# Modulation vectors by one multiply-and-sum per 128 outputs on VectorE instead of chains and column sums

## The diff under test

The host lays the modulation weights out with outputs as rows. A unit is still 256 outputs and 1 MB, but an output now sits on a partition and its 1024 weights along the columns. SiLU(c) is needed as a row on every partition: GpSimd loads `c` broadcast to 128 partitions, ScalarE applies SiLU to 128x1024, and one instruction of VectorE per 128 outputs multiplies the weights with that row, in place, and sums along the columns into one column of `mcol`. The column sums on TensorE and their waits go, as do the column of ones and the row of `c` in the parameter tile. Other stages use the memory of `c_row`, so one row of it is kept in DRAM, written once, and read back twice, each time ahead of the next group of units.

```diff
-    mraw = place("mraw", [P, 2, KC, 256], at=o); o += 16384
-    macc = place("macc", [P, 6, 256], at=o); o += 6144
-    macc2 = place("macc2", [P, 2, 256], at=o); o += 2048
+    mraw = place("mraw", [P, 2, 2, D], at=o); o += 16384
+    c_row = place("c_row", [P, D], at=o); o += 4096
+    mcol = place("mcol", [P, 6, 2], at=o); o += 64
...
# TensorE
-        def mod_columns(units):
-
-            for u in range(units):
-                pe.wait_ge(mod_acc, MODS + turns(mod_acc))
-                for j in range(2):
-                    last = nc.tensor.matmul(ps[:, 6, 2 * u + j:2 * u + j + 1], macc[:, u, P * j:P * j + P], ones_c[:],
-                                            start=True, stop=True, skip_group_check=True)
-            last.then_inc(mod_cols, 1)
...
         def turns_out():
 
-            if mods_behind[0]:
-                pe.wait_ge(mod_done, turns(mod_done, mods_behind[0]))
-                mods_behind[0] = 0
             pe.wait_ge(turned_free, turns.seen.get("turned_free", 0) + 4)
...
# ScalarE
-                act.wait_ge(turned_hi, KC + 1)
-                nc.scalar.activation(c_silu[:], cols[:, C_C:C_C + KC], ACT.Silu).then_inc(c_ready, 1)
+                act.wait_ge(c_in, 16)
+                nc.scalar.activation(c_row[:], c_row[:], ACT.Silu).then_inc(c_ready, 1)
...
# VectorE
         def mod_units(first, count):
 
+            if first == 0 and count:
+                dve.wait_ge(mod_done, turns(mod_done))
             for b in range(first, first + count):
                 dve.wait_ge(mod_raw[b % 2], turns(mod_raw[b % 2], 16))
-                for k in range(KC // 2):
-                    for chain, o in enumerate((macc[:, b, :], macc2[:, b % 2, :])):
-                        kk = k + KC // 2 * chain
-                        w, c = mraw[:, b % 2, kk, :], c_silu[:, kk:kk + 1]
-                        if k:
-
-                            dve.wait_ge(mod_step, turns(mod_step))
-                            last = nc.vector.scalar_tensor_tensor(out=o, in0=w, scalar=c, in1=o, op0=ALU.mult,
-                                                                  op1=ALU.add)
-                        else:
-                            last = nc.vector.tensor_scalar(o, w, c, None, ALU.mult)
-                        last.then_inc(mod_step, 1)
-                dve.wait_ge(mod_step, turns(mod_step, 2))
-                nc.vector.tensor_tensor(macc[:, b, :], macc[:, b, :], macc2[:, b % 2, :], ALU.add).then_inc(mod_acc, 1)
+                for j in range(2):
+                    w = mraw[:, b % 2, j, :]
+                    last = nc.vector.tensor_tensor_reduce(w, w, c_row[:], 1.0, 0.0, ALU.mult, ALU.add,
+                                                          mcol[:, b, j:j + 1])
+                last.then_inc(mod_acc, 1)
 
         def mod_store(units, col):
-            dve.wait_ge(mod_cols, turns(mod_cols))
-            nc.vector.tensor_tensor(modv[:, bass.ds(col, 2 * units)], ps[:, 6, 0:2 * units],
+            dve.wait_ge(mod_acc, MODS + turns(mod_acc, units))
+            nc.vector.tensor_tensor(modv[:, bass.ds(col, 2 * units)], mcol[:, 0:units, :].rearrange("p u j -> p (u j)"),
                                     cols[:, bass.ds(C_MODB + col, 2 * units)], ALU.add).then_inc(mod_done, 1)
...
# GpSimd
         def mod_loads(turns_, units, w, first):
 
-            v = w.rearrange("(k p) c -> p k c", p=P)
+            v = w.rearrange("(c p) k -> p c k", p=P)
...
-                    pool.dma_start(mraw[:, u % 2, :, :], v[:, :, bass.ds(256 * units * i + 256 * (first + u), 256)]) \
+                    pool.dma_start(mraw[:, u % 2, :, :], v[:, bass.ds(2 * units * i + 2 * (first + u), 2), :]) \
                         .then_inc(mod_raw[u % 2], 16)
...
         pool.wait_ge(raw_full[1], 16)
+        pool.dma_start(c_row[:], a["c_2"].to_broadcast([P, D])).then_inc(c_in, 16)
         mod_loads(3, QK_MODS, a["mod_w_2"][0], 0)
         mod_loads(1, 4, a["mod_w_2"][0], 12)
+        pool.wait_ge(c_ready, 1)
+        pool.dma_start(c_line[:], c_row[0:1, :]).then_inc(c_kept, 16)
+        pool.wait_ge(c_kept, 16)
...
         pool.wait_ge(logw_ready, 5 * KC)
+        pool.dma_start(c_row[:], c_line[:].to_broadcast([P, D])).then_inc(c_in, 16)
...
         block_roots(branch_block, True)
+        pool.dma_start(c_row[:], c_line[:].to_broadcast([P, D])).then_inc(c_in, 16)
         mod_loads(2, 4, a["mod_w_2"][1], 16)
...
+    given["mod_w_2"] = np.ascontiguousarray(given["mod_w_2"].transpose(0, 2, 1))
+    given["kv_mod_w_2"] = np.ascontiguousarray(given["kv_mod_w_2"].T)
```

More of the change, by code:

```diff
@@ L156, in param_rows @@
          ("ssm_conv_b", rows(a["ssm_conv_b_2"][0])), ("ssm_norm", rows(a["ssm_norm_2"][0]))],
-        [("ssm_taps", a["ssm_conv_w_2"][0].rearrange("w (r c) -> (w r) c", c=P)), ("c", rows(a["c_2"][0])),
+        [("ssm_taps", a["ssm_conv_w_2"][0].rearrange("w (r c) -> (w r) c", c=P)),
          ("cmp_pos_v", a["cmp_pos_v_2"].rearrange("(r two) d -> r (two d)", two=2))],
@@ L166, in param_rows @@
             row += src.shape[0]
-N_PARAMS = 2 + 15
+N_PARAMS = 2 + 14
 N_MOD = 2 * 48 + 16
 NSA_PARAMS = 6
-SET_UP = 6
+SET_UP = 5
 FREE0 = 4
@@ L193, in build @@
     top = [33 * LINE]
+    c_line = nc.dram_tensor("c_line", (1, D), F32)
     def place(name, shape, dt=F32, at=None):
@@ L228, in build @@
     neg_half = place("neg_half", [P, 16])
-    ones_c = place("ones_c", [P, 1])
-    c_silu = place("c_silu", [P, KC])
     modv = place("modv", [P, N_MOD])
@@ L422, in build @@
     mod_acc = sem("mod_acc")
-    mod_step = sem("mod_step")
-    mod_cols = sem("mod_cols")
     mod_done = sem("mod_done")
+    c_in = sem("c_in")
     c_ready = sem("c_ready")
+    c_kept = sem("c_kept")
     diag_ready = sem("diag_ready")
@@ L532, in build @@
     C_SCB, C_SNORM = 216, 240
-    C_SCW, C_C = 256, 352
+    C_SCW = 256
     C_MODB = 384
-    C_POS = (496, 360)
+    C_POS = (496, 352)
     def feature_units(w, c0):
@@ L714, in banks_out @@
             pe.wait_ge(free, turns.seen.get(free.name, 0) + FREE0)
-        mods_behind = [0]
         def turns_out():
-            if mods_behind[0]:
-                pe.wait_ge(mod_done, turns(mod_done, mods_behind[0]))
-                mods_behind[0] = 0
             pe.wait_ge(turned_free, turns.seen.get("turned_free", 0) + 4)
@@ L786, in first_turn, with first_pair, feature_pairs @@
                             last.then_inc(marks, 1)
-        def first_pair(before, turn, free=bank_free, mods=0):
+        def first_pair(before, turn, free=bank_free):
             first_turn(before, turn, lambda u: pe.wait_ge(free, turns(free)))
[L791 to L795, removed]
+        def feature_pairs(pairs, ah, al, n=SEQ, free=bank_free, behind=None, extra={}, out=True):
             banks_out()
-            with turns.loop(pe, pairs, {unit_ready: 2, free: 4, mod_acc: mods} | extra):
+            with turns.loop(pe, pairs, {unit_ready: 2, free: 4} | extra):
                 feature_turn(ah, al, n, free, behind)
-                if mods:
-                    mod_columns(mods)
-            mods_behind[0] += pairs if mods else 0
             if out and free is not bank_free:
@@ L867, in last_half, with token_product @@
             block(b, 3, True)
-        def token_product(ah, al, kc, free, turn=None, mods=0, rows=False, before_unit=None):
+        def token_product(ah, al, kc, free, turn=None, rows=False, before_unit=None):
             token_half(ah, al, kc, TB, free, before_unit)
-            if mods:
-                mod_columns(mods)
-                mods_behind[0] += 1
             if rows:
@@ L889, in hidden_units, with token_pairs @@
             return lambda u: pe.wait_ge(hid_ready, base + sum(unit_chunks(kc, u)))
-        def token_pairs(halves, ah, al, kc=KC, nt=TB, mods=0, free=bank_free):
+        def token_pairs(halves, ah, al, kc=KC, nt=TB, free=bank_free):
             banks_out()
-            with turns.loop(pe, halves, {unit_ready: -(-kc // 4), free: nt, mod_acc: mods}):
+            with turns.loop(pe, halves, {unit_ready: -(-kc // 4), free: nt}):
                 token_half(ah, al, kc, nt, free)
-                if mods:
-                    mod_columns(mods)
-            mods_behind[0] += halves if mods else 0
             if free is not bank_free:
                 banks_out(free)
-        def mod_columns(units):
-            for u in range(units):
-                pe.wait_ge(mod_acc, MODS + turns(mod_acc))
-                for j in range(2):
-                    last = nc.tensor.matmul(ps[:, 6, 2 * u + j:2 * u + j + 1], macc[:, u, P * j:P * j + P], ones_c[:],
-                                            start=True, stop=True, skip_group_check=True)
-            last.then_inc(mod_cols, 1)
         def to_features(src, blocks=TB, chunks=KC, ready=None):
@@ L1141, in gate_rows_of, with gated_ffn @@
             last.then_inc(gate_rows, 1)
-        def gated_ffn(turn=None, mods=False):
+        def gated_ffn(turn=None):
             def value_free(u):
@@ L1147, in value_free, with gated_pairs @@
```

(54 more changed lines are left out.)

## What the kernel has to compute

```python
cs = jax.nn.silu(c)                                   # (1, 1024)
for i in range(2):
    # mod_w: (2, 1024, 6144), mod_b: (2, 6144)
    sh_m, sc_m, g_m, sh_f, sc_f, g_f = jnp.split(cs @ mod_w[i] + mod_b[i], 6, axis=-1)
    ...
    h = adaln(x, norm_pre_mix[i], sh_m, sc_m)         # rmsnorm(x) * gain * (1 + sc_m) + sh_m
    ...
# the shared keys and values: kv_mod_w is (1024, 2048)
shift, scale = jnp.split(cs @ kv_mod_w + kv_mod_b, 2, axis=-1)
```

## The kernel as it stood

| what | before |
|---|---|
| measured time, median of 3 | 2636.99 us |
| profiled execution, span | 2640.7 us |
| TensorE matmuls busy | 2532.1 us (96%) |
| TensorE weight loads busy | 2053.1 us (78%) |
| VectorE busy | 1363.1 us (52%) |
| ScalarE busy | 1066.8 us (40%) |
| GpSimd busy | 221.9 us (8%) |
| `mraw` loads, issue to landing | 5.6 us median |

### One profiled run, no edit

How to read it: one execution, slowest core, us unless ns; L and a number is a source line. 1 busy time by engine, 2 the same in 40 slices (tenths; PEclk the granted TensorE clock), 3 DMA queues, 4 the chain that set the end, 5 groups by cost and what they waited for, 6 DMA issues and landing times.

```text
span 2640.7 us, 34610 instructions
## 1 busy us (share of the span) xinstructions
PE 2532.1 (96%) x13220; PEld 2053.1 (78%) x13220; DVE 1363.1 (52%) x1896; ACT 1066.8 (40%) x1572; POOL 221.9 (8%) x257
## 2 busy tenths in 40 slices
PE   8988899999999989999999999999998999999999
PEld 6855588788887878786688888888866777888887
DVE  4756456678853365426636653245545554533323
ACT  3246432334552155437724233233435554533322
POOL 0101101010000010002101100000011110100000
PEclk9988999999999999999999999999999999999999
DMA  6710154335423222220024632223310110223232
GB/s 227 268 58 1 42 198 144 128 112 191 149 84 117 96 67 82 94 96 17 9 96 164 234 124 91 97 96 97 112 33 19 24 48 30 75 96 97 91 107 80
DMA packets 178698, 263.31 MB, mean 100 GB/s; under 512 B 8232, under 2 KB 127904, under 8 KB 178592
## 3 DMA queue, kind: packets, MB, share of 16 engines
q1 hardware_dynamic: 157600, 194.72, 22.5%
q0 software_dynamic: 15232, 58.72, 6.3%
q10 hardware_dynamic: 5760, 8.38, 0.9%
HBM read 255.51 MB, written 2.10 MB: 98 GB/s over the span
## 4 chain that ended last, share of the span: by engine, by line
PE 81%; DVE 9%; ACT 4%; POOL 2%; issue 2%; DMA 1%; DVEq 0%; SPq 0%; ACTq 0%; POOLq 0%
PE ps L708 22%; PE ps L710 22%; PE ps L709 22%; PE ps L1382 3%; PE ps L934 2%; DVE wlo L2303 2%; PE ps L1496 1%; PE ps L1012 1%; ACT whi L1631 1%; PE ps L1471 1%; PE ps L1322 1%; DVE modulated L2386 1%; DVE macc L2320 1%; DVE actl L2307 1%; POOL diag L3226 1%
## 5 line engine op out<-in xcount | busy, mean ns | idle before, releaser
L2303 DVE TENSOR_TENSOR wlo<-raw,whi 128x2048 fp32r<-128x2048 f32 x180 | 412.3, 2291 | 692.5 <-ACT whi L1631 692.5
L708 PE MATMUL ps<-acth,wlo 128*128 128x512 f32 (+1 forms) x1888 | 704.3, 373 | 24.8 <-DVE wlo L2303 14.4
L710 PE MATMUL ps<-acth,whi 128*128 128x512 f32 (+1 forms) x1888 | 697.1, 369 | 0.0
L709 PE MATMUL ps<-actl,whi 128*128 128x512 f32 (+1 forms) x1888 | 697.0, 369 | 0.0
L1631 ACT ACTIVATE whi<-raw 128x2048 fp32r<-128x2048 f32 x180 | 343.8, 1910 | 562.5 <-PE ps L710 560.9
L708 PEld LDWEIGHTS ps<-acth,wlo 128*128 128x128 f32 x1888 | 358.0, 190 | 89.5 <-DVE actl L2307 8.9
L710 PEld LDWEIGHTS ps<-acth,whi 128*128 128x128 f32 x1888 | 358.0, 190 | 59.9
L709 PEld LDWEIGHTS ps<-actl,whi 128*128 128x128 f32 x1888 | 358.0, 190 | 59.3 <-issue 1.2
L708 PE MATMUL ps<-whi,hid_l 128*128 128x512 f32 x528 | 207.8, 394 | 5.2 <-DVE conv_t L2608 3.4
L709 PE MATMUL ps<-wlo,hid_h 128*128 128x512 f32 x528 | 206.0, 390 | 0.0
L710 PE MATMUL ps<-whi,hid_h 128*128 128x512 f32 x528 | 205.9, 390 | 0.0
(11 more groups left out here) (344 smaller groups left out, 3615.8 us busy)
## 6 DMA issues: line engine op xcount, KB each, us to landing
mraw<-in_mod_w POOLq DMA_DIRECT2D x48, 1024.0 KB, 5.6
raw<-in_ffn_w_in SPq DMA_DIRECT2D x44, 1024.0 KB, 4.9
raw<-in_ffn_up SPq DMA_DIRECT2D x22, 1024.0 KB, 4.9
raw<-in_ssm_w_in SPq DMA_DIRECT2D x20, 1024.0 KB, 5.1
raw<-in_ffn_w_out SPq DMA_DIRECT2D x20, 1024.0 KB, 4.9
raw<-in_sb_win SPq DMA_DIRECT2D x12, 1024.0 KB, 5.0
raw<-in_ffn_down SPq DMA_DIRECT2D x10, 1024.0 KB, 4.9
raw<-in_xa_wkv SPq DMA_DIRECT2D x8, 1024.0 KB, 5.0
```

The source lines that it names most:

```text
L708: nc.tensor.matmul(o, ll, rh, start=start, stop=False, skip_group_check=True)
L709: nc.tensor.matmul(o, lh, rl, start=False, stop=False, skip_group_check=True)
L710: return nc.tensor.matmul(o, lh, rh, start=False, stop=stop, skip_group_check=True)
L2303: nc.vector.tensor_tensor(wlo[:, slot, :], raw[:, slot, :], whi[:, slot, :].bitcast(F32), ALU.subtract) \
```

## Expected

TensorE, busy for 96% of the span, was taken to set the pace over most of the kernel. 2637.0 - 20.8 (passes) - 6 (VectorE on the path) + 1 (new costs) = 2611.2 us; range 2600 to 2625.

## Timing with the edit

New time over old: 0.9892, so faster.

The kernel after takes 2610.24 us (median of 4 runs, 2606.05 to 2611.56) against 2637.99 us for the kernel before on the same occasion: a ratio of 0.9892, with a 95% interval from 0.9879 to 0.9904. That is 27.8 us less. A later set of runs of the same kernel gave 0.9886 (0.9869 to 0.9903). The profiled execution went from 2640.7 to 2609.8 us, 30.9 us less, so its rows explain slightly more than the median gained.

A forecast was written before the change was run, and what follows sets the result against it.

The forecast's parts named there:

- The smaller terms: Beside the passes: 3 us for gaps already free, 6 us less for VectorE on the path, 1 us of new costs.
- The passes in TensorE's queue: Column sums leave TensorE: 224 passes at 1.70 us per 16, 23.8 us, less 3 us for gaps already free.
- gaps that were free: Gaps of passes where TensorE waits for something else anyway: 3 us taken off the 23.8 us.
- VectorE's length: VectorE's units of 256 outputs: 4.0 us busy becomes 2.6 us, up to 80 us less in 56 units, nearly all off the path.
- The wait before the first scores: TensorE's 3.18 us idle behind two VectorE units mostly goes; with two later stages of two units each, 6 us.
- The new costs: One SiLU over 1024 columns on ScalarE instead of 8, two reloads of c's row on GpSimd: 1 us.
- The way to the other side: VectorE's summing form takes four times as long, 10.2 us a unit: about 2720 us; chance of slower 0.05.

## Looking back

### Why the prediction was right, and where its reasons were not

The forecast was 2611 us (2600 to 2625) and the kernel took 2610.24 us. The main cause of the gain is the one it named: the 224 one-column passes that TensorE no longer makes between its products, three quarters of it. The smaller terms were less well founded, and that the sum came within 1 us is in part luck.

**The passes in TensorE's queue: shown, and the main cause.** The prediction charged 224 one-column passes at 1.70 us per 16, or 23.8 us, and took 3 us off for gaps that were free. With these passes alone put back into the new kernel, over constant data and with nothing to wait for, it took 2633.42 us, and its ratio to the old kernel went from 0.9892 to 0.9973. That is 21.4 us of the 28.5 us that the new kernel gains by its ratio, against 20.8 us forecast. Conversely, the old kernel with its chains on VectorE but without the passes and their waits, the sum over the partitions left out, took 2615.85 us, 0.9903 of the old time. One reason that the prediction gave does not hold: it said that busy time understates the passes, but the old profile has 26.0 us busy for them, more than the 23.8 us of the gaps. The gap is 1.70/16 = 106 ns a pass with one column moving; that it is the load of the 128 columns of weights that takes this time is argued, as no run changed their number. The Trainium skill, "TensorE: Matmul & The Clock Gate", section "LDWEIGHTS (loading the stationary operand)", puts a weight load at its columns divided by 1.2, in ns; worked out for 128 columns, that is an estimate of 107 ns. The pitch of 106 ns agrees; the rows of these weight loads are 187 to 192 ns long and overlap.

**VectorE's length.** The prediction put a multiply-and-sum at 1.28 us, from a multiply-add of the same size, and it took 1.22 us with a pitch of 1.14 us. So a unit fell from about 3.4 us in step to 2.3 us and VectorE's busy time by 57.7 us, not by the 80 us that was given as a bound from busy times that overlap. The Trainium skill, "VectorE: DVE Perf Modes", section "The TRN2 errata — SBUF-src ops pay a fixed extra latency per instruction", gives (N+151)/0.96 ns for a float32 tensor_tensor; worked out for 1024, that is an estimate of 1224 ns. The median of the multiply-and-sum here is 1221 ns. That most of VectorE's saving lies off the path was right: with the old chains kept and only the passes, their waits and the sum over the partitions gone, the kernel was 0.11% slower than the new one, 2.9 us, with intervals that overlap. The two profiles put it at 6.4 us. How much of these few microseconds is real stays open.

**The wait before the first scores: right that it goes, wrong why.** The prediction read a stop of 3.18 us as the result of two long units ahead of an evacuation, to be shortened by faster units. The runs say otherwise. With the old chains and no passes on TensorE, the scores started at 130.53 us, although VectorE finished its units at 130.7 us and stored the vectors at 135.23 us. With the new fast units and TensorE told again to wait for the stored vectors, it stood still for 4.4 us at the same place. The stop came from the sums having used a PSUM bank that the scores need, so that all of TensorE had to wait until VectorE had read it. Taking the sums off TensorE removed it whatever the speed of VectorE: with each multiply-and-sum made twice the scores still started at 131.0 us. The prediction also priced the stop at its length alone. After it the old profile has the granted clock at 0.53 and 0.61 in two windows of 4 us, and the same work from the first scores on took 2.2 us longer than without a stop, so the stop cost 5.3 us and not 3.18. Putting all such waits back cost 4.5 us by the ratios. Waits and length of units together make 7.4 us by the ratios beside 6 us forecast, so the size of the term came out while its explanation did not. In both differences the intervals overlap.

**The new costs.** The prediction charged 1 us for SiLU over 1024 columns and for the reloads of the row of `c`. SiLU took 1.06 us on ScalarE and the two reloads 0.57 and 0.65 us on GpSimd, and no engine waited for that row. No cost shows. But something else was lost that the prediction did not have. The stages of TensorE that hold units of this work took 36.6 us less in the new profile than in the old one (35.3 us in a second profile of the new kernel), while the two stretches without any took 5.7 us more (3.5 us). One of them, from the first diagonal product before Mamba to the gate rows after the scan, is 2.4 us longer. In the first 20 us of the scan the granted clock was 0.83 after and 0.91 before; a second profile of the new kernel has the same 0.83, the four kernels with one thing put back, left out or doubled have 0.91 and the old length, and why it is so is not settled. The other, the last stretch of the kernel, was shorter in the old profile (649.4 us) than in every other one (650.2 to 652.7 us); what share of that is chance the profiles cannot say. A gain larger than forecast and a loss that was not forecast met at the number.

**The way to the other side.** A multiply-and-sum four times as long would have made the kernel slower. It was not slow. But the danger behind it was real: with each multiply-and-sum made twice, the kernel took 1.0036 of the old time, 39.6 us over the new one, where 5 to 20 us had been expected of a VectorE that is mostly off the path. TensorE then waited 13.0 us for the gated values of the feed-forward part, 7.6 us for the residual sums and 7.1 us for one evacuation of values.

### What to carry to other kernels

In a kernel that TensorE bounds, price a small matmul by the gap that it leaves in the stream and not by its columns: here 106 ns for one column, 224 times. Its busy time, 116 ns a pass, would have been a little too much. Look at what else it holds: a result in a shared PSUM bank makes later products wait for the engine that reads it, and such a wait goes only with the result, not with a faster reader. And an engine with half its time free has slack only up to the next buffer that the bounding engine wants, so 58 us less on VectorE gained 3 to 6 us, while 134 us more cost about 39.

### What the runs showed of the hardware

The stop of TensorE before the first scores cost more than its length, as the clock fell after it. These windows of the kernel with the waits put back (start and end, length, busy us of TensorE, its weight loads, VectorE, ScalarE and GpSimd, granted clock, DMA share, GB/s) show the stop, and then the clock at 0.50 and 0.72, so at 1.2 instead of 2.4 GHz for a time, although work had come back:

```profile
126.00:130.00 4.00, 4.00 (x20) 3.30 (x19) 4.00 (x9) 0.00 (x0) 0.00 (x0) 1.00 0.66 232
130.00:134.00 4.00, 0.58 (x3) 0.16 (x1) 2.49 (x3) 3.19 (x2) 0.00 (x0) 0.93 0.01 2
134.00:138.00 4.00, 3.02 (x8) 1.14 (x10) 1.50 (x3) 0.00 (x0) 0.00 (x0) 0.50 0.41 114
138.00:142.00 4.00, 4.00 (x21) 2.96 (x18) 1.88 (x2) 1.82 (x2) 0.00 (x0) 0.72 0.43 153
142.00:146.00 4.00, 4.00 (x20) 3.29 (x19) 1.30 (x2) 3.58 (x4) 0.00 (x0) 1.00 0.00 0
```

The three middle windows of the kernel after have no stop and a full clock:

```profile
130.00:134.00 4.00, 4.00 (x25) 2.25 (x25) 2.49 (x3) 3.19 (x2) 0.00 (x0) 1.00 0.01 2
134.00:138.00 4.00, 4.00 (x19) 3.28 (x18) 3.27 (x4) 1.76 (x2) 0.00 (x0) 1.00 0.42 100
138.00:142.00 4.00, 4.00 (x19) 3.33 (x18) 1.24 (x2) 3.65 (x4) 0.00 (x0) 1.00 0.46 162
```

From the first scores to the next group of them TensorE does the same work in every kernel. In the kernel with the waits put back:

```profile
134.98 2.08 PE L928 MATMUL ps<-q_t,k_t 64*128 64x512 f32 x4 [4.40 <-DVE modv L2317]
...
151.05 0.70 PE L928 MATMUL ps<-q_t,k_t 64*128 64x256 f32 x2
```

In the kernel after:

```profile
130.58 1.13 PE L907 MATMUL ps<-q_t,k_t 64*128 64x512 f32 x4
...
144.21 0.70 PE L907 MATMUL ps<-q_t,k_t 64*128 64x256 f32 x2
```

That is 16.07 us against 13.63 us, so the wait of 4.4 us cost 6.8 us. The kernels without a stop agree to 0.01 us: 13.63 us in a second profile of the kernel after and with the old chains but no passes, 13.64 us with the passes put back. The kernel before, with its stop of 3.18 us, took 15.79 us, so that stop cost 5.3 us.

The layout also changed what GpSimd spends on issuing a load of 1 MB: 704 and 713 ns (medians for the two weights) with runs of 4 KB in DRAM, where it was 882 ns with runs of 1 KB. The transfers landed no sooner.
